# A token block asked for ahead of the modulation units, and its features turned between them

### What is the reference?

```python
c_act = jax.nn.silu(c)
mod = c_act @ ada_w[layer] + ada_b[layer]
sh_m, sc_m, g_m, sh_f, sc_f, g_f = jnp.split(mod, 6, axis=-1)
h = modulate(rms_norm(x, pre_mix_g[layer]), sh_m, sc_m)   # h*(1+scale)+shift
y = gmlp_mixer(h, ...)        # begins with z = gelu(h @ w_in + b_in)
```

### Which lines change?

SyncE asks for x first, ahead of all eight units, and paces the later units by the landing of earlier ones. TensorE makes feature chunks 0 to 3 right behind its first unit, chunk 4 behind the second and chunks 5 to 7 behind the third, and the last columns of the modulation come behind all of them. VectorE makes the diagonal before its second unit. ScalarE keeps the chunks in that order, and makes the high parts of both weight units of the first group before it begins with those of the features; before, these were interleaved with the chunks.

```diff
@@ SyncE @@
+            sp.dma_start(x_tok[:], io["x"][0].rearrange("(b p) d -> p b d", p=P)).then_inc(x_landed, 16)
             dve_unit(0)
             pe_unit(0)
             dve_unit(1)
-            sp.dma_start(x_tok[:], io["x"][0].rearrange("(b p) d -> p b d", p=P)).then_inc(x_landed, 16)
+            sp.wait_ge(x_landed, 16)
             pe_unit(1)
-            sp.wait_ge(x_landed, 16)
+            sp.wait_ge(ada_next_in[0], 16)
             dve_unit(2)
             pe_unit(2)
+            sp.wait_ge(ada_next_in[1], 16)
             dve_unit(3)
             dve_unit(4)
             load_group(sp, "mlp_v", 0, 0)
@@ ScalarE @@
-            for wide, src in enumerate((ada_ps, bank(1))):
+            def keep_chunk(k):
+                act.wait_ge(xt_ps, k + 1)
+                act.activation(x_first[:, k, :], XT_BANKS[k % len(XT_BANKS)], ACT.Copy).then_inc(kept_ready, 1)
+            def keep_row(wide, src):
                 act.wait_ge(row_ps, wide + 1)
                 act.activation(ada_first[0:1, wide, 0, :], src[0:1, :], ACT.Copy).then_inc(row_sb, 1)
-            for k in range(DC):
-                act.wait_ge(xt_ps, k + 1)
-                act.activation(x_first[:, k, :], XT_BANKS[k % len(XT_BANKS)], ACT.Copy).then_inc(kept_ready, 1)
-                if k < 2:
-                    split_hi(act, S["mlp_v"], 0, 0, slice(k, k + 1))
-                if k >= 3:
-                    hi_chunks("h0", 1, hh, k - 3)
+            for k in range(4):
+                keep_chunk(k)
+            keep_row(0, ada_ps)
+            keep_chunk(4)
+            keep_row(1, bank(1))
+            for k in range(5, DC):
+                keep_chunk(k)
+            split_hi(act, S["mlp_v"], 0, 0)
+            hi_chunks("h0", DC - 3, hh)
             hi_chunks("h0", 3, hh, DC - 3)
@@ TensorE @@
-            def first_to_features():
-
-                pe.wait_ge(diag_ready, 1)
-                for k in range(DC):
+            def first_to_features(k0, k1):
+
+                for k in range(k0, k1):
                     if k >= len(XT_BANKS):
                         pe.wait_ge(kept_ready, k - len(XT_BANKS) + 1)
-                    if k == 2:
-                        row_columns(1)
-                    if k == 3:
-                        setup_sums(3, 3).then_inc(ada_first_ps, 1)
                     for b in range(NB):
                         ins = pe.matmul(XT_BANKS[k % len(XT_BANKS)][:, b * P:(b + 1) * P], x_tok[:, b, k * P:(k + 1) * P], inv_diag[:, b, :],
                                         start=True, stop=True)
@@ TensorE, behind row_unit(0) and the transposes of the parameter rows @@
+            pe.wait_ge(diag_ready, 1)
+            pe.wait_ge(par_ok, 3)
+            first_to_features(0, 4)
+            row_unit(1, ada_ps[0:1, :]).then_inc(row_ps, 1)
             setup_sums(2, 1)
-            row_unit(1, ada_ps[0:1, :]).then_inc(row_ps, 1)
-            pe.wait_ge(par_ok, 3)
+            first_to_features(4, 5)
             row_unit(2, bank(1)[0:1, :])
             pe.wait_ge(ada_setup_ready, 2)
             pe.matmul(bank(1)[0:1, :], ones[:, 0:1], ada_setup[:, 0, :], start=False, stop=True).then_inc(row_ps, 1)
             row_columns(0)
-            first_to_features()
+            first_to_features(5, DC)
+            row_columns(1)
+            setup_sums(3, 3).then_inc(ada_first_ps, 1)
@@ VectorE @@
             ada_unit(0)
-            ada_unit(1)
+            inverse_deviation(0)
+            dve.tensor_tensor(inv_diag[:], ident[:].unsqueeze(1).broadcast_to([P, NB, P]),
+                              small[:, 4:8].unsqueeze(2).broadcast_to([P, NB, P]), ALU.mult).then_inc(diag_ready, 1)
             for n, (dst, r) in enumerate(((par_a, 112), (par_b, 104), (par_c, 74))):
                 dve.wait_ge(par_t, n + 1)
                 dve.tensor_copy(dst[:, 0:r], bank(1 + n)[:, 0:r]).then_inc(par_ok, 1)
-            inverse_deviation(0)
-            dve.tensor_tensor(inv_diag[:], ident[:].unsqueeze(1).broadcast_to([P, NB, P]),
-                              small[:, 4:8].unsqueeze(2).broadcast_to([P, NB, P]), ALU.mult).then_inc(diag_ready, 1)
+            ada_unit(1)
             ada_unit(2)
             ada_unit(3)
             ada_unit(4)
```

### What did one profiled run look like?

One profiled execution on the slowest core, in us unless ns is written; L12 is line 12 of the kernel. 1 busy time (PEld: TensorE's weight loads), 2 busy tenths in 40 slices (PEclk: granted clock), 3 DMA queues, 4 the chain that ended last, 5 costly groups with the idle time before them and its releaser, 6 DMA issues. The chain is left out here.

```text
span 1967.3 us, 28126 instructions
## 1 busy us (share of the span) xinstructions
PE 1931.9 (98%) x10814; PEld 1648.4 (84%) x10814; DVE 793.6 (40%) x1389; ACT 723.1 (37%) x1180; POOL 987.1 (50%) x550
## 2 busy tenths in 40 slices
PE   7999999999999999999999999999999999999998
PEld 4998888988888888988888888888886988777998
DVE  5666534544344145544644101010227770137223
ACT  4224224422222255354546222222344322356324
POOL 1535554555454445576744555554443444535752
PEclk9999999999999999999999999999999999999999
DMA  9554443565566323232112333322232334321232
GB/s 351 164 167 160 157 171 94 171 193 183 173 203 203 107 75 90 84 102 98 54 49 73 99 96 96 96 96 97 87 77 75 95 97 102 93 62 39 65 107 87
DMA packets 216229, 230.70 MB, mean 117 GB/s; under 512 B 15456, under 2 KB 177032, under 8 KB 215864
## 3 DMA queue, kind: packets, MB, share of 16 engines
q1 hardware_dynamic: 211296, 213.28, 35.1%
q10 hardware_dynamic: 4824, 15.88, 2.4%
HBM read 226.33 MB, written 2.79 MB: 116 GB/s over the span
## 5 line engine op out<-in xcount | busy, mean ns | idle before, releaser
L789 POOL TENSOR_TENSOR w_lo<-raw,w_hi 128x1024 fp32r<-128x1024 f32 (+1 forms) x296 | 720.4, 2447 | 490.7 <-ACT w_hi L782 475.8
L1499 PE MATMUL acc<-hh,w_hi 128*128 128x512 f32 (+1 forms) x1472 | 552.8, 376 | 5.6 <-POOL w_lo L789 3.7
L1499 PE MATMUL acc<-hh,w_lo 128*128 128x512 f32 (+1 forms) x1472 | 547.0, 372 | 0.0
L1499 PE MATMUL acc<-hl,w_hi 128*128 128x512 f32 (+1 forms) x1472 | 546.7, 371 | 0.0
L782 ACT ACTIVATE w_hi<-raw 128x1024 fp32r<-128x1024 f32 (+1 forms) x292 | 304.1, 1052 | 396.4 <-DMA raw<-in_ffn_w_down 154.0
L1499 PEld LDWEIGHTS acc<-hh,w_hi 128*128 128x128 f32 x1472 | 277.8, 189 | 61.8 <-issue 13.3
L1499 PEld LDWEIGHTS acc<-hh,w_lo 128*128 128x128 f32 x1472 | 277.7, 189 | 48.1
L1499 PEld LDWEIGHTS acc<-hl,w_hi 128*128 128x128 f32 x1472 | 277.9, 189 | 46.1 <-issue 0.2
L2064 DVE SCALAR_TENSOR_TENSOR ada_wide<-ada_raw,c_act,ada_wide 128x1024 f32<-128x1024 f32 x84 | 159.7, 1901 | 153.3 <-DMA ada_raw<-in_ada_w 117.6
L1499 PE MATMUL acc<-w_hi,hh 128*128 128x256 f32 x672 | 192.1, 286 | 0.0
L1499 PE MATMUL acc<-w_hi,hl 128*128 128x256 f32 x672 | 190.5, 283 | 0.0
(11 more groups left out here) (558 smaller groups left out, 2952.3 us busy)
## 6 DMA issues: line engine op xcount, KB each, us to landing
raw<-in_ffn_w_gu SPq DMA_DIRECT2D x176, 256.0 KB, 3.2
raw<-in_w_in SPq DMA_DIRECT2D x52, 512.0 KB, 3.6
ada_raw<-in_ada_w SPq DMA_DIRECT2D x50, 512.0 KB, 6.0
raw<-in_ffn_w_down SPq DMA_DIRECT2D x44, 512.0 KB, 3.6
raw<-in_a_w_in SPq DMA_DIRECT2D x32, 512.0 KB, 3.7
ada_raw<-in_ada_w ACTq DMA_DIRECT2D x30, 512.0 KB, 5.6
raw<-in_a_w_out SPq DMA_DIRECT2D x16, 512.0 KB, 3.6
ada_raw<-in_kv_ada_w SPq DMA_DIRECT2D x16, 512.0 KB, 5.4
```

The source lines that it names most:

```text
L789: eng.tensor_tensor(w_lo[:, s, part, :], raw[:, s, part, :], w_hi[:, s, part, :].bitcast(F32), ALU.subtract).then_inc(w_split, 1)
L1499: ins = pe.matmul(out, w, x, start=first and n == 0, stop=last and n == len(pairs) - 1, skip_group_check=check)
```

### How long did it take before?

| | before |
|---|---|
| median of 3 runs | 1967.82 us (1967.56 to 1968.06) |
| profiled execution | 1969.01 us, span 1967.3 us |
| PE (TensorE) busy | 1931.9 us, 98% |
| DVE (VectorE) busy | 793.6 us, 40% |
| ACT (ScalarE) busy | 723.1 us, 37% |
| POOL (GpSimd) busy | 987.1 us, 50% |

### What was predicted before the run?

TensorE was taken to bound the kernel, so a later mlp_v GEMM start passes to the end: 43.75 + 0.8 - 40.64 = 3.9 us, plus 0.2, to 1971.9 us, 8 in 10 between 1969.8 and 1975.0; slower 0.55.

### Faster or slower?

About level: a run takes 0.33% more time than it did.

| | before | changed |
|---|---|---|
| median of 9 runs each | 1967.64 us (1967.37 to 1969.41) | 1974.37 us (1973.83 to 1977.38) |
| profiled execution, span | 1967.3 us | 1975.7 us |
| PE busy | 1931.9 us, 98% | 1933.0 us, 98% |

The changed kernel takes 1.0033 times as long (95% interval 1.0025 to 1.0042), 6.7 us more. Its profiled execution is the slowest of its nine (1977.38 us).

A forecast was written before the change was run, and what follows sets the result against it.

The forecast's parts named there:

- TensorE's first unit of `ada_w` lands later by x's 2 MB: Load queue: with x in front, at 2.75 us per MB, TensorE's unit 0 lands 5.5 us later, at 15.0 us.
- TensorE's stretch from there: TensorE from 15.0 us: unit 5.6, about 1.1 for transposes and copies, features at 21.7, then 19.2 without waiting, to 40.9.
- The way to no slowdown: TensorE through before VectorE's last unit: GEMM starts at 39.2, waits 0.8 later, ends at 1967.2 us; same time given 0.41.
- The bare chain behind the columns: Ahead of the GEMM: 2.83 us from modulation add to first low part, formerly hidden under five feature chunks, to 43.75.
- The clock: TensorE's clock might fall again in the gap before the features; only the reason for the range's upper side.
- The wait for the second low weight part: In the GEMM: GpSimd's second low weight part ends 6.5 us behind the first low part, wanted after 5.7: 0.8 more.
- hand-overs: Allowance of 0.2 us for hand-overs, added to the 3.9 us of the other terms.

### Why was the prediction right about the loss and where its sum was off?

**What decided the outcome.** The change slows the kernel by 6.7 us (1974.37 against 1967.64) because it puts the last modulation columns behind all the feature work on TensorE. The GEMM needs scaled features, and these need the columns; before, five feature chunks ran on TensorE while VectorE and ScalarE worked through that chain, now TensorE stands still for 4.23 us. With the columns ahead of the last three chunks again, ScalarE's high weight parts earlier and everything else as changed, the idle time was gone and the kernel took 1969.76 us; with the high parts alone moved it took 1973.04.

**TensorE's first unit of `ada_w` lands later by x's 2 MB: right.** Forecast 15.0 us, measured 15.16. This delay is not the loss itself: the new load order alone in the old kernel took 1967.61 us, no different from before.

**TensorE's stretch from there: a little short.** Forecast to end at 40.9 us, it ended at 41.98. Of the 1.1 us, 0.8 lie ahead of the features, which began at 22.47 instead of 21.7. The forecast gave the first unit 5.6 us, the time of the second unit before; the first had taken 5.97 there and took 6.29 here. This is no fixed size: in six kernels and executions with x in front it lay between 5.09 and 6.29 us. The unit does run at half pace, as forecast: its weight loads follow 0.85 us apart, those of the second unit 0.43, though the windows view prints a clock of 1.00 for both. The rest of the 1.1 us lies in the work behind, 19.5 us instead of 19.2.

**The way to no slowdown: not taken.** It asked that TensorE be through before VectorE's last unit. That unit ended at 34.94 us, TensorE's columns at 41.98.

**The bare chain behind the columns: right in kind, mis-sized.** The forecast let TensorE wait for the chain from the modulation add to the end of the first low part of the features, and took its 2.83 us from the trace of before; it took 4.04 (42.02 to 46.06). The difference is one instruction of eight columns. The scale column was carried over at 0.54 us, and took 1.77, to 44.04, and GpSimd's first low weight part ended at 44.02. The change had moved that low part there, through ScalarE's later high parts; the step did not look at what else would run at that time. With ScalarE's high weight parts moved earlier, and so the low part out of the way, the same instruction took 0.17 us. Even the old 0.54 was such a wait, as the timeline of the kernel before shows:

```profile
34.22 2.90 POOL L789 TENSOR_TENSOR w_lo<-raw,w_hi 128x1024 fp32r<-128x1024 f32 x1 [29.89 <-ACT w_hi L782]
...
36.60 0.54 DVE L2105 SCALAR_TENSOR_TENSOR scol<-mod,par_b 128x8 f32<-128x8 f32 x1
```

There the scale column ends at 37.14 and the low part at 37.12. The Trainium skill, "SBUF — State Buffer", section "SBUF: two separate sides", says that VectorE and GpSimd share a pair of ports under an exclusive lock, and that a VectorE operation with two SBUF inputs waits for a GpSimd one that reads SBUF and started first. The traces agree: the scale column reads two tiles of SBUF, as the low part does, and ended within 0.03 us of the low part's end in the changed kernel (44.04 and 44.02), in the one before (37.14 and 37.12) and in the one with the columns put ahead (39.07 and 39.04), while the add just ahead of it, with one of its two inputs in PSUM, took 0.17 us beside the same low part.

**The clock: left out of the sum.** The forecast named a falling clock only as a risk, in a short gap ahead of the features. There it stayed full. It fell in the long gap that the forecast itself had made, between the columns and the GEMM: granted clock 1.00 from 22 to 44 us, 0.63 from 44 to 46 and 0.50 from 46 to 50, and the GEMM's first matmuls ran 0.21 us apart instead of 0.12, which cost 2.25 us in one execution and 1.82 in another. With the gap filled by products that nothing reads the GEMM started at about the same time (46.36 us) and at full clock. The Trainium skill, "TensorE: Matmul & The Clock Gate", section "What's actually happening", puts it as "the default state is throttled, and activity releases the throttle"; these traces agree, at 0.50 behind 4.23 us without a matmul and 1.00 with the gap filled. That the gap alone brings the fall is not shown: the sixteen matmuls just ahead of it have one column each, and behind such matmuls the clock also fell without a gap, as told at the end.

**The wait for the second low weight part: 0.8 us forecast, none measured.** That part ended at 52.53, and a GEMM at half clock was not yet there. In the kernel with the gap filled TensorE idled 0.4 us for it, and with the columns put ahead the same wait put the GEMM back by 0.8 us: the term is real and was covered by the clock.

**The sum.** Forecast 3.9 us and 0.2 for hand-overs, to 1971.9; measured 6.7. The trace has 1.34 us of longer work, 4.23 of idle time, 1.6 of it the wait of the scale column, and 2.25 of half clock, 7.82 in all in that execution, the slowest of nine. That 1974.37 still lies within the stated 1969.8 to 1975.0 is in part luck: the room above 1971.9 was left for a clock that falls ahead of the features, which did not happen, and the longer scale column, the longer work and a fall in another place used it up.

### What carries over to other kernels?

When work is reordered on the engine that bounds a stage, ask what its last instruction releases: whatever others must still do behind it is bare time, so the piece with the longest chain behind it goes ahead of the pieces that nobody waits for. A gap that such an order opens is priced twice where TensorE's clock falls in it, once as idle time (4.23 us here) and once as the half clock behind it (about 2 in the traces). And a chain's duration is carried over from an old trace only after looking at what will run beside it: an eight-column instruction took 0.17, 0.54 or 1.77 us by what GpSimd was doing.

### What was not expected of the hardware?

The granted clock also falls where the profile calls TensorE busy all the time. In the kernel before it is half in a stretch behind 246 us, right behind sixteen matmuls of one column each; the timeline and the windows view:

```profile
244.08 1.95 PE L1670 MATMUL ada_ps<-ones,ada_wide 128*128 128x1 f32 x16 [0.33 <-DVEq L2067]
```

```profile
244.00:246.00 2.00, 1.92 (x17) 1.92 (x18) 1.72 (x3) 0.00 (x0) 0.00 (x0) 1.00 0.03 8
246.00:250.00 4.00, 4.00 (x12) 3.17 (x12) 0.98 (x2) 1.60 (x3) 0.00 (x0) 0.57 0.09 6
```

The changed kernel, with the same sixteen matmuls at 251.92, kept its clock there (1.00 from 250 to 258), and had such a stretch at 628 to 632 instead, right behind a later sixteen:

```profile
625.82 1.92 PE L1677 MATMUL ada_ps<-ones,ada_wide 128*128 128x1 f32 x16
```

```profile
628.00:632.00 4.00, 4.00 (x12) 3.12 (x11) 2.53 (x2) 0.00 (x0) 1.12 (x1) 0.57 0.82 277
```

So did its second execution (0.51 from 627 to 630.5), and the kernel with the gap filled fell behind the sixteen at 250.48 (0.52 from 252.5 to 256). Each of the eight traces has twelve such groups of sixteen; four of these 96 were followed by a fall. A fifth fall of this kind is the one at 39 us with the columns put ahead, which follows 24 matmuls of one column. So every fall with TensorE busy came within a microsecond of the end of such a group, and most groups brought none.

In the kernel before and the changed one each moves everything behind it by 1.6 to 1.9 us. That is as much as the single runs of the kernel before spread, 1967.4 to 1969.4. In 25 further runs of that kernel on one chip, the seven with a mean granted clock of 0.996 took 1969.05 us or more, and of the other 18 (0.997 or 0.998) all but one took 1968.73 or less. So a difference of this size between two executions says nothing of a change; what brings the fall in one execution and not in another was not tried.
